# Elementwise products of the mixer stage moved from VectorE to GpSimd in a two-layer hybrid decoder trunk

**Profile.** One profiled execution on the slowest core, in us unless ns is written; L12 is line 12 of the kernel. 1 busy time (PEld: TensorE's weight loads), 2 busy tenths in 40 slices (PEclk: granted clock), 3 DMA queues, 4 the chain that ended last, 5 costly groups with the idle time before them and its releaser, 6 DMA issues.

```text
span 2552.0 us, 36557 instructions
## 1 busy us (share of the span) xinstructions
PE 2423.6 (95%) x14932; PEld 2175.8 (85%) x14932; DVE 1896.6 (74%) x2064; ACT 1166.0 (46%) x1507; POOL 170.0 (7%) x116
## 2 busy tenths in 40 slices
PE   2499999999999999999999999999999999999997
PEld 2498987878989989989979898887898998998986
DVE  6888997788977887878777568768897555555556
ACT  0264475545433534534436446655444353443442
POOL 0001200010011011011010020001001101101101
PEclk9999999999999999999999999999999999999999
DMA  9898576887898898898875535678688656656653
GB/s 390 339 337 282 172 234 235 281 320 248 296 313 322 282 328 300 298 317 298 295 233 157 166 102 166 209 253 329 232 294 298 185 186 192 188 185 194 182 190 108
DMA packets 176076, 634.01 MB, mean 248 GB/s; under 512 B 20188, under 2 KB 20772, under 8 KB 174500
## 3 DMA queue, kind: packets, MB, share of 16 engines
q1 hardware_dynamic: 171648, 614.80, 71.2%
q0 software_dynamic: 2576, 14.68, 1.5%
q10 hardware_dynamic: 1684, 2.19, 0.2%
HBM read 629.50 MB, written 2.10 MB: 247 GB/s over the span
## 4 chain that ended last, share of the span: by engine, by line
PE 85%; DVE 7%; DMA 4%; issue 2%; ACT 1%; ACTq 0%; DVEq 0%
PE PB L1519 43%; PE PB L1528 28%; PE PB L1487 8%; DMA ADR<-in_w_ada 2%; DVE ACC L905 1%; PE PB L1501 1%; DMA RAW<-in_w_ada 1%; DVE WL L992 1%; PE PB L1425 1%; PE PB L1472 1%; DMA RAW<-in_w_in 1%; PE PB L1557 1%; PE PB L1432 1%; DVE SM L1194 0%; DMA ST<-in_ln_b 0%
## 5 line engine op out<-in xcount | busy, mean ns | idle before, releaser
L992 DVE TENSOR_TENSOR WL<-RAW,WH 128x1024 fp32r<-128x1024 f32 (+1 forms) x800 | 997.7, 1254 | 487.2 <-ACT WH L627 486.3
L627 ACT ACTIVATE WH<-RAW 128x1024 fp32r<-128x1024 f32 (+1 forms) x800 | 833.5, 1044 | 1116.9 <-PE PB L1519 568.5
L1528 PE MATMUL PB<-HTh,WH 128*128 128x256 f32 x2176 | 620.0, 285 | 0.0
L1528 PE MATMUL PB<-HTh,WL 128*128 128x256 f32 x2176 | 616.0, 283 | 0.0
L1528 PE MATMUL PB<-HTl,WH 128*128 128x256 f32 x2176 | 615.8, 283 | 0.0
L905 DVE SCALAR_TENSOR_TENSOR ACC<-ADR,CT,ACC 128x1024 f32<-128x1024 f32 x300 | 392.4, 1308 | 54.6 <-DMA ADR<-in_w_ada 52.5
L1528 PEld LDWEIGHTS PB<-HTh,WH 128*128 128x128 f32 x2176 | 417.7, 192 | 0.8 <-issue 0.5
L1528 PEld LDWEIGHTS PB<-HTl,WH 128*128 128x128 f32 x2176 | 417.6, 192 | 0.8 <-issue 0.5
L1528 PEld LDWEIGHTS PB<-HTh,WL 128*128 128x128 f32 x2176 | 417.4, 192 | 0.0
L1519 PE MATMUL PB<-WH,T2h 128*128 128x512 f32 x1208 | 376.8, 393 | 5.8 <-DVE T2l L998 5.8
L1519 PE MATMUL PB<-WL,T2h 128*128 128x512 f32 x1208 | 373.1, 390 | 0.0
(11 more groups left out here) (279 smaller groups left out, 2111.4 us busy)
## 6 DMA issues: line engine op xcount, KB each, us to landing
RAW<-in_w SPq DMA_DIRECT2D x512, 512.0 KB, 4.7
ADR<-in_w_ada SPq DMA_DIRECT2D x320, 512.0 KB, 5.2
RAW<-in_w_in SPq DMA_DIRECT2D x192, 512.0 KB, 3.8
RAW<-in_w_ada SPq DMA_DIRECT2D x64, 512.0 KB, 16.0
RAW<-in_w_out SPq DMA_DIRECT2D x64, 512.0 KB, 6.0
RAW<-in_w_in SPq DMA_DIRECT2D x32, 264.0 KB, 2.9
GB<-in_b_ada POOLq DMA_DIRECT2D x8, 512.0 KB, 7.5
LNG<-in_ln_g POOLq DMA_DIRECT2D x4, 1024.0 KB, 6.9
```

Of the source, the lines that this page charges most:

```text
L627: act.activation(WH[:, wh_slot(layer, n), 0:w], RAW[:, k, 0:w], ACT.Copy).then_inc(hi_done.sem, 1)
L992: tt(WL[:, k, 0:w], RAW[:, k, 0:w], WH[:, wh_slot(layer, n), 0:w].bitcast(F32), ALU.subtract).then_inc(lo_done.sem, 1)
L1528: ins = mm(dst, w[:, slot[w is WL], cols], a[:, kt, :], start=first and i == 0 and j % 2 == 0, stop=last and i == 2, skip_group_check=True)
```

**Timings so far.**

| | us |
|---|---|
| median of 3 | 2553.8 |
| lowest, highest | 2550.09, 2554.59 |
| profiled execution | 2553.8 |
| its span | 2552.0 |

**Task.**

```python
def apply_rotary(t, cos, sin):
    half = t.shape[-1] // 2
    t1, t2 = t[..., :half], t[..., half:]
    return jnp.concatenate([t1 * cos - t2 * sin, t1 * sin + t2 * cos], axis=-1)

def retention(q, k, v, g, positions):
    ...
    q = apply_rotary(q, cos, sin)
    k = apply_rotary(k, cos, sin) * (RET_HEAD_DIM ** -0.5)
    ...
    o = rms_norm(chunked_scalar_decay(q, k, v, log_a, RET_CHUNK))
    return jax.nn.silu(g.astype(jnp.float32)) * o.reshape(b, l, RET_DIM)

def hgrn2(q, f_raw, i, g, lb, norm_w):
    ...
    o = rms_norm(o).reshape(b, l, HG_DIM) * norm_w
    return o * jax.nn.silu(g.astype(jnp.float32))

def mamba2(z, xbc, dt_raw, conv_w, conv_b, dt_bias, a_log, d_skip, norm_w):
    ...
    y = chunked_scalar_decay(cm, bm, xs * dt[..., None], dt * a, M_CHUNK)
    y = y + xs * d_skip[:, None]
    ...

for l in range(DEPTH):
    ...
    y = hybrid_mixer(h, ...)                      # h @ w_in, three head groups, @ w_out
    x = layer_norm(ALPHA * x + (1.0 + g_m) * y, ...)
    h = x * (1.0 + sc_f) + sh_f
    y = jnp.square(jax.nn.relu(h @ w1[l])) @ w2[l]
    x = layer_norm(ALPHA * x + (1.0 + g_f) * y, ...)
```

**Change tried.** Five groups of products go from VectorE's queue to GpSimd's. The eight small products of LF (row factor and gate in one operation each) become two GpSimd operations of 1024 columns, first the gate, which does not wait for the row factor, and then the row factor; so do those of RO, for which ScalarE first copies the 2 x 512 columns out of PSUM. XD is placed at (4, 13) instead of (4, 15), the skip product of XS at (5, 0) instead of (5, 1), and the two halves of the rotation at (5, 4) and (5, 8) instead of (5, 3), (5, 4), (5, 11) and (5, 14). `link` makes GpSimd wait for its own operation before it goes on; `bc` broadcasts.

```diff
--- before.py
+++ after.py
@@ -317,8 +317,7 @@
         m_z = Signal("m_z", 1)
         m_sq = Signal("m_sq", 1)
         m_rows = Signal("m_rows", 1)
-        r_prod = Signal("r_prod", 2)
-        r_rot = Signal("r_rot", 2)
+        r_rot = Signal("r_rot", 1)
         r_T = Signal("r_T", 1)
         r_Te = Signal("r_Te", 1)
         r_s = Signal("r_s", 2)
@@ -551,9 +550,53 @@
                             if i >= 2:
                                 pool.wait_ge(hg_s.sem, hg_s.at(layer, i))
                             pool.tensor_tensor(CROSSK[:, :], E2[:, i % 2, 7, :], KTt[:, i // 2, 0:P], ALU.mult)
+                        if at == (4, 6):
+                            pool.wait_ge(hg_oe.sem, hg_oe.at(layer, 8))
+                            link(pool.tensor_tensor(LF[:, :, :], LF[:, :, :], SG[:, :, :], ALU.mult))
+                            pool.wait_ge(rs_out.sem, rs_out.at(layer, 1))
+                            lf8 = LF[:, :, :].rearrange("p t (h d) -> p (t h) d", d=P)
+                            pool.tensor_tensor(lf8, lf8, bc(RR[:, 0:8].unsqueeze(2), [P, 8, P]), ALU.mult
+                                               ).then_inc(hg_rows.sem, 1)
+                        if at == (4, 13):
+                            pool.wait_ge(dt_ready.sem, dt_ready.at(layer, 1))
+                            pool.wait_ge(xs_rows.sem, xs_rows.at(layer, 2))
+                            for r in range(2):
+                                xs = XS[:, r, :].rearrange("p (h d) -> p h d", d=64)
+                                xd = XD[:, r, :].rearrange("p (h d) -> p h d", d=64)
+                                ins = pool.tensor_tensor(xd, xs, bc(DTC[:, r, 0, :].unsqueeze(2), [P, 16, 64]),
+                                                         ALU.mult)
+                            ins.then_inc(xd_ready.sem, 1)
+                        if at == (5, 0):
+                            for r in range(2):
+                                xs = XS[:, r, :].rearrange("p (h d) -> p h d", d=64)
+                                ins = pool.tensor_tensor(xs, xs, bc(cMD[:, :].unsqueeze(2), [P, 16, 64]), ALU.mult)
+                            ins.then_inc(xsd_ready.sem, 1)
+                        if at in ((5, 4), (5, 8)):
+                            r = kt // 4 - 1
+                            if r == 0:
+                                pool.wait_ge(set_free.sem, set_free.at(layer, 5))
+                            qk = QK[:, r, :].rearrange("p (h f) -> p h f", f=64)
+                            a1 = RA1[:, :].rearrange("p (h f) -> p h f", f=64)
+                            b1 = RB1[:, :].rearrange("p (h f) -> p h f", f=64)
+                            pool.tensor_tensor(a1, qk, bc(COS[:, r, :].unsqueeze(1), [P, 16, 64]), ALU.mult)
+                            link(pool.tensor_tensor(b1, qk, bc(SIN[:, r, :].unsqueeze(1), [P, 16, 64]), ALU.mult))
+                            qh = QK[:, r, :].rearrange("p (h s f) -> p h s f", s=2, f=64)
+                            ah = RA1[:, :].rearrange("p (h s f) -> p h s f", s=2, f=64)
+                            bh = RB1[:, :].rearrange("p (h s f) -> p h s f", s=2, f=64)
+                            pool.tensor_tensor(qh[:, :, 0, :], ah[:, :, 0, :], bh[:, :, 1, :], ALU.subtract)
+                            ins = pool.tensor_tensor(qh[:, :, 1, :], bh[:, :, 0, :], ah[:, :, 1, :], ALU.add)
+                            if r == 0:
+                                link(ins)
+                            else:
+                                ins.then_inc(r_rot.sem, 1)
                         if at == (6, 10):
                             pool.wait_ge(r_oe.sem, r_oe.at(layer, 1))
                             load_gate_bias(layer, 0, 0)
+                            link(pool.tensor_tensor(RO[:, :, :], RO[:, :, :], RSG[:, :, :], ALU.mult))
+                            pool.wait_ge(rs_out.sem, rs_out.at(layer, 2))
+                            ro8 = RO[:, :, :].rearrange("p t (h d) -> p (t h) d", d=P)
+                            pool.tensor_tensor(ro8, ro8, bc(RR[:, 0:8].unsqueeze(2), [P, 8, P]), ALU.mult
+                                               ).then_inc(r_rows.sem, 1)
                         if at == (7, 5):
                             pool.wait_ge(m_sq.sem, m_sq.at(layer, 1))
                             load_gate_bias(layer, 0, 1)
@@ -843,6 +886,7 @@
                         if at == (6, 9):
                             act.wait_ge(r_o.sem, r_o.at(layer, 1))
                             for t in range(2):
+                                act.activation(RO[:, t, :], work(6, t)[:, :], ACT.Copy)
                                 for h in range(4):
                                     ins = act.activation(JUNK[:, 4 * t + h, :], work(6, t)[:, h * P:(h + 1) * P], ACT.Square,
                                                          accum_out=SSQ[:, t * 4 + h:t * 4 + h + 1])
@@ -1252,12 +1296,6 @@
                         if at == (4, 6):
                             dve.wait_ge(hg_oe.sem, hg_oe.at(layer, 8))
                             rms(layer, 1, 8, P)
-                            dve.wait_ge(rs_out.sem, rs_out.at(layer, 1))
-                            for i in range(8):
-                                lf = LF[:, i // 4, (i % 4) * P:(i % 4 + 1) * P]
-                                ins = stt(lf, lf, RR[:, i:i + 1], SG[:, i // 4, (i % 4) * P:(i % 4 + 1) * P],
-                                          ALU.mult, ALU.mult)
-                            ins.then_inc(hg_rows.sem, 1)
                         if at == (4, 7):
 
 
@@ -1280,37 +1318,6 @@
                             dve.wait_ge(m_s.sem, m_s.at(layer, gr + 1))
                             tt(SB[:, gr, :], work(4, 3 if gr == 0 else 0)[:, 0:384], K[:, K_TRI:K_TRI + 384],
                                ALU.mult).then_inc(m_sm.sem, 1)
-                        if at == (4, 15):
-                            dve.wait_ge(dt_ready.sem, dt_ready.at(layer, 1))
-                            dve.wait_ge(xs_rows.sem, xs_rows.at(layer, 2))
-                            for r in range(2):
-                                xs = XS[:, r, :].rearrange("p (h d) -> p h d", d=64)
-                                xd = XD[:, r, :].rearrange("p (h d) -> p h d", d=64)
-                                ins = tt(xd, xs, bc(DTC[:, r, 0, :].unsqueeze(2), [P, 16, 64]), ALU.mult)
-                            ins.then_inc(xd_ready.sem, 1)
-                        if at == (5, 1):
-                            for r in range(2):
-                                xs = XS[:, r, :].rearrange("p (h d) -> p h d", d=64)
-                                ins = tt(xs, xs, bc(cMD[:, :].unsqueeze(2), [P, 16, 64]), ALU.mult)
-                            ins.then_inc(xsd_ready.sem, 1)
-                        if at in ((5, 3), (5, 11)):
-                            r = kt // 11
-                            dve.wait_ge(set_free.sem, set_free.at(layer, 5))
-                            qk = QK[:, r, :].rearrange("p (h f) -> p h f", f=64)
-                            a1 = RA1[:, :].rearrange("p (h f) -> p h f", f=64)
-                            b1 = RB1[:, :].rearrange("p (h f) -> p h f", f=64)
-                            if r:
-                                dve.wait_ge(r_rot.sem, r_rot.at(layer, 1))
-                            tt(a1, qk, bc(COS[:, r, :].unsqueeze(1), [P, 16, 64]), ALU.mult)
-                            tt(b1, qk, bc(SIN[:, r, :].unsqueeze(1), [P, 16, 64]), ALU.mult).then_inc(r_prod.sem, 1)
-                        if at in ((5, 4), (5, 14)):
-                            r = kt // 14
-                            dve.wait_ge(r_prod.sem, r_prod.at(layer, r + 1))
-                            qh = QK[:, r, :].rearrange("p (h s f) -> p h s f", s=2, f=64)
-                            ah = RA1[:, :].rearrange("p (h s f) -> p h s f", s=2, f=64)
-                            bh = RB1[:, :].rearrange("p (h s f) -> p h s f", s=2, f=64)
-                            tt(qh[:, :, 0, :], ah[:, :, 0, :], bh[:, :, 1, :], ALU.subtract)
-                            tt(qh[:, :, 1, :], bh[:, :, 0, :], ah[:, :, 1, :], ALU.add).then_inc(r_rot.sem, 1)
                         if p == 5 and kt in M_MUL:
                             i = M_MUL.index(kt)
                             dve.wait_ge(m_exp.sem, m_exp.at(layer, i + 1))
@@ -1336,12 +1343,6 @@
                         if at == (6, 9):
                             dve.wait_ge(r_oe.sem, r_oe.at(layer, 1))
                             rms(layer, 2, 8, P)
-                            dve.wait_ge(rs_out.sem, rs_out.at(layer, 2))
-                            for i in range(8):
-                                cols = slice((i % 4) * P, (i % 4 + 1) * P)
-                                ins = stt(RO[:, i // 4, cols], work(6, i // 4)[:, cols], RR[:, i:i + 1],
-                                          RSG[:, i // 4, cols], ALU.mult, ALU.mult)
-                            ins.then_inc(r_rows.sem, 1)
                         if at == (6, 14):
```

(2 more changed lines are left out.)

**Effect.** Slower: a run takes 0.73% more time than it did.

| | before | after |
|---|---|---|
| median of 3, us | 2553.8 | 2568.55 |
| lowest, highest, us | 2550.09, 2554.59 | 2568.52, 2571.52 |
| profiled execution and its span, us | 2553.8, 2552.0 | 2575.91, 2574.1 |
| ratio after / before, 95% interval | | 1.0073 [1.0058, 1.0087] |

The change made the kernel slower by 0.73%, which is 18.6 us of 2553.8. The ratio rests on more executions than the medians of three, which lie 14.8 us apart: the thirteen recorded ones of the kernel after run from 2567.35 to 2575.91 us, with a median of 2571.95. The two profiled executions lie 22.1 us apart.

What follows compares the result with a forecast made beforehand. The prediction took TensorE to bound the stage. About 6 us charged in layer 0, 0.9 us returned at XS and nothing in layer 1 gave 2553.8 + 5 = 2559 us, range 2551 to 2568.

Steps and rivals of the forecast that it cites:

- at most 2.4 us can come back: Layer 0: TensorE waits 1.5 us for the first MW product and 0.9 us for XS; removing VectorE work returns at most these.
- hold VectorE for some 32 us per layer: Each layer: fourteen GpSimd products of 1024 columns, about 2.3 us each, during which VectorE is largely held.
- 17 us taken away: Each layer: fourteen products of 1024 columns leave VectorE, at 1.22 us each about 17 us, an estimate by size.
- Up to the first MW product VectorE's queue grows by about 8.5 us: Ahead of the first MW product: LF, XD, XS and first rotation add roughly 1 + 2.2 + 2.2 + 3.1 us.
- The second half of the rotation falls into the stretch with 6.6 us of VectorE slack: After the first MW product: the second rotation mostly fills a stretch with 6.6 us of VectorE slack.
- TensorE is charged 6 us in layer 0: Layer 0: some hold meets VectorE idle time or is absorbed by four units split ahead, leaving TensorE about 6 us.
- The 0.9 us that the sum gave back at XS: Layer 0: TensorE's 0.9 us wait for XS was to be returned, set against the 6 us charge.
- the sum: Whole kernel: 2553.8 + 5 = 2559 us, from the layer 0 charge and the XS return.
- Nothing in layer 1: Layer 1: no charge to TensorE, because VectorE has fewer conditioning products there.

**Why the prediction was wrong.**

The main cause: the rotation products given to GpSimd read their operands from SBUF, and beside each of them one VectorE instruction with two inputs in SBUF took 2.3 to 3.4 us instead of 1.2 to 1.3. In layer 0 both halves of the rotation ran ahead of the first Mamba product, VectorE reached it 8.7 us later, and TensorE, which bounds the kernel, waited for it 11.7 us instead of 1.5. With the rotation left out and GpSimd doing memsets, which read nothing, for about the same total time in its place the kernel took 2552.9 us beside 2552.56 for the kernel before (ratio 1.0003 [0.9991, 1.0014]); with the rotation alone given to GpSimd it took 2576.07 us beside 2553.6. Of the 22.1 us between the profiled executions before and after, 14.2 us are idle time of TensorE, 13.1 of them at the Mamba products, and 7.9 us are a lower clock.

- **TensorE bounds the stage, VectorE counts only where TensorE waits for it, and at most 2.4 us can come back.** Right. VectorE is busy 74% of the span before and after, yet one place in its queue cost over 10 us. With the rotation taken off VectorE and GpSimd holding nothing (the memsets) the kernel gained nothing that can be told from noise: 2552.9 us beside 2552.56.
- **GpSimd and VectorE run one at a time; fourteen times 1024 columns, at 2.3 us each on GpSimd, hold VectorE for some 32 us per layer, for 17 us taken away.** The direction was right, the sizes were not. GpSimd was busy 49 us more per layer, and the instructions left on VectorE kept it busy 24.5 us longer, for 16.7 us taken away. The 17 us came out near by luck: VectorE gave up only twelve times 1024 columns, but two of these as small products of 128 columns at 0.34 us each. And it is not GpSimd's being busy that holds VectorE: beside the memsets VectorE kept its usual lengths, and beside GpSimd's additions to X in the kernel before 64 VectorE products with one input in PSUM took 0.676 to 0.686 us throughout, while a subtraction with both inputs in SBUF took 2.02 us instead of 1.2. The Trainium skill, on the page "SBUF — State Buffer", section "Who interferes with whom", has the rule: a VectorE instruction with two SBUF inputs contends with a GpSimd one that reads SBUF, not with one that only writes it. The runs agree on both sides: 1.28 us beside memsets of 0.95 us, 3.4 us beside products of 3.4 us.
- **Up to the first MW product VectorE's queue grows by about 8.5 us.** This sum came out near the measured 8.7 us by luck, with wrong terms. It held 2.2 us each for XD and XS, 3.1 us for the first half of the rotation and nothing for the second. In fact four VectorE instructions beside XD and XS took 9.7 us instead of 4.2, for 4.7 us taken away, which is 0.8 us net instead of 4.4. Eight beside the rotation took 22.7 us instead of about 10: some 6.4 us for each half, of which only the first gave something back, 3.8 us. With the rotation alone back on VectorE the kernel took 2558.96 us (ratio 1.0017).
- **The second half of the rotation falls into the stretch with 6.6 us of VectorE slack, behind the first MW product.** This step failed. (5, 8) is a place in GpSimd's own program, not a time. The second half waits for nothing but the first, so it ran at 387.7 to 398.6 us, ahead of the first MW product. A wait that holds only the second half until that product is done cut TensorE's wait to 5.9 us and the time to 2558.82 us (ratio 1.0022), with the same products on the same engines.
- **TensorE is charged 6 us in layer 0, as the rest is absorbed by VectorE's idle time and the four units split ahead.** This step failed too: nothing was absorbed at MW. Weight units split ahead keep TensorE fed only up to the unit in which it waits for MW itself, and MW stands in VectorE's queue behind the same subtractions. VectorE was already busy 24.73 of 26 us ahead of it, and TensorE already waited there. So the whole delay passed on: the product came 8.7 us later and TensorE, which in this execution was ahead in pass 4 already, came to it 1.5 us earlier (at 388.9 instead of 390.4 us), which is the wait's growth of 10.2 us. The 0.9 us that the sum gave back at XS did not come back: that wait stayed at 0.9 us.
- **Nothing in layer 1.** It failed too. TensorE waits 2.9 us for MW there, and the delay grows by 4.7 us from pass 4 to pass 6. With the second half held until the first MW product that wait was gone; so VectorE has slack there for one half of the rotation ahead of MW, but not for both.
- **The clock was left out of the sum.** After its 11.7 us of idle time TensorE ran at a granted clock of 0.64 on average from 400 to 410 us, where it had 1.00 before: some of the products go at 1.2 instead of 2.4 GHz. The delay in layer 0's passes 5 and 6 is 13.8 us, 3.6 more than the wait's growth. The granted clocks account for that, by an estimate from the rows: 3.6 us in 400 to 410 (0.64) and 1.7 us in 438 to 466 (0.94, before 1.00), less 1.7 us that the kernel before lost in 390 to 400 (0.83).
- **Outside the passes of the change** the delay grew by 6.2 us between the layers: 1.6 us of longer wait for T2l, 0.8 us for ACC, and the rest about the size of a clock of 0.93 in 950 to 1000 us (1.00 before), 3.5 us by the same estimate. A smaller drop comes at nearly the same place in the kernel with memsets (0.91 in 950 to 970 us, 1.8 us), whose median shows no loss. So a part of the 7.9 us of clock is not due to the rotation; how large it is, and why the clock falls there, stays open.

Is there a place that makes the change pay? None of those tried did. With both halves directly after the first MW product the kernel took 2566.29 us: VectorE was late for the second, third and fourth, and TensorE was busy 11.1 us longer at a lower clock but idle only 4.7 us longer. With the first half after the first product and the second after the fifth it took 2571.38 us, with TensorE waiting 5.6 us (layer 0) and 3.4 us (layer 1) for the addition to XS. I expected 2552 to 2561 us of them, because VectorE has slack behind the first product, and missed twice: in pass 5 TensorE takes something from VectorE every unit or so, the slack between takes about one half of a rotation, and the lower clock came with short waits as well.

**What to carry to other kernels.**

Before giving an elementwise product to GpSimd, ask whether it reads SBUF while VectorE runs instructions with both inputs in SBUF: here the instructions left on VectorE grew by 49.0 us for 33.3 us taken away. Count the growth against the first thing in VectorE's queue that the bounding engine waits for, not against VectorE's busy share. The place of a piece in a program's loop is no time: an engine with an empty queue runs it as soon as its semaphores allow, so bind it with a wait if it must fall into a gap, and measure how long the gap is.

**What the runs showed of the hardware that was not expected.**

VectorE without pauses can hold GpSimd off for long, although the GpSimd product shows as started. XD's first product shows as started at 354.50 us, its two took 10.81 us, and VectorE ran at its usual lengths until a pause of some 0.07 us after 361.16 us (360.62 + 0.54); only then are its instructions stretched. In the kernel after, VectorE, then GpSimd:

```profile
358.29 1.21 DVE L1036 TENSOR_TENSOR WL<-RAW,WH 128x1024 fp32r<-128x1024 f32 x1
...
360.62 0.54 DVE L1319 TENSOR_TENSOR SB<-PB,K 128x384 f32<-128x384 f32 x1
361.23 2.31 DVE L1036 TENSOR_TENSOR WL<-RAW,WH 128x1024 fp32r<-128x1024 f32 x1
363.47 2.92 DVE L949 SCALAR_TENSOR_TENSOR ACC<-ADR,CT,ACC 128x1024 f32<-128x1024 f32 x1
...
354.50 10.81 POOL L566 TENSOR_TENSOR XD<-XS,DTC 128x1024 f32<-128x1024 f32 x2 [9.35 <-ACT DTC L861]
```

So XD and XS, slow as they were on GpSimd (4.4 and 4.0 us on average), held VectorE for only 5.5 us in layer 0, and the rotation, whose products alternated with VectorE's instructions one for one, for 12.7 us, although both kept GpSimd busy for 22 us. What decides between the two patterns was not tested. The memset needed 0.95 us for 1024 columns, where the rotation's two kinds of product needed 2.9 and 3.4 us on average.
